# Both factor rows of a gated-DeltaNet gram in one PSUM bank and one step, and the work around the grams in another order

**Trace summary.** The page is one execution under the profiler, slowest core; times in us unless marked ns, Lnnn a source line. Parts: engine busy times, 40 slices in busy tenths (PEclk is TensorE's granted clock), DMA queues, the critical chain, the costliest instruction groups (busy, mean ns, idle before and its releaser), DMA issues.

```text
span 377.3 us, 5434 instructions; the slowest of 8 cores (372.5 to 377.3 us)
## 1 busy us (share of the span) xinstructions
PE 330.1 (87%) x2248; PEld 203.1 (54%) x2248; DVE 168.4 (45%) x402; ACT 107.3 (28%) x184; POOL 0.2 (0%) x4
## 2 busy tenths in 40 slices
PE   2999998899899949599968899999987899999764
PEld 1777784676546635478855668477553233333111
DVE  1443346949996482774582545352445111010100
ACT  2346715264253504502230222721311001010100
POOL 0000000000000000000000000000000000000000
PEclk9999999999999979699998999999999999999998
DMA  7999991625565915030229994660899999999992
GB/s 139 288 281 331 305 331 45 222 113 221 178 244 199 314 70 222 0 113 14 100 72 293 325 339 202 192 231 25 258 311 350 338 334 340 341 345 337 340 336 76
DMA packets 13545, 86.00 MB, mean 228 GB/s; under 512 B 1616, under 2 KB 1616, under 8 KB 4176
## 3 DMA queue, kind: packets, MB, share of 16 engines
q1 hardware_dynamic: 13520, 85.65, 68.3%
HBM read 85.38 MB, written 0.26 MB: 227 GB/s over the span
## 4 chain that ended last, share of the span: by engine, by line
PE 58%; DVE 18%; DMA 13%; ACT 5%; issue 3%; SPq 2%; DVEq 0%; ACTq 0%
PE dense L675 18%; DMA late_ring<-in_stream 9%; PE dense L584 6%; PE dense L585 5%; PE dense L586 5%; DMA ring<-in_stream 4%; DVE conv_kv L1439 2%; DVE w_lo L1358 2%; PE mixer L703 2%; PE mixer L974 2%; PE mixer L675 2%; PE mixer L692 2%; PE mixer L889 2%; SPq L546 1%; PE mixer L709 1%
## 5 line engine op out<-in xcount | busy, mean ns | idle before, releaser
L1358 DVE TENSOR_TENSOR w_lo<-ring,w_hi 128x1024 fp32r<-128x1024 f32 x23 | 27.9, 1222 | 29.0 <-ACT w_hi L1048 28.6
L584 PE MATMUL dense<-hT,w_hi 128*128 128x512 f32 x88 | 35.6, 405 | 2.8 <-DVE mixers L1296 1.4
L675 PE MATMUL dense<-late_ring,slab_G 128*64 128x512 f32 x144 | 33.4, 598 | 5.2 <-DMA late_ring<-in_stream 5.2
L586 PE MATMUL dense<-hT,w_lo 128*128 128x512 f32 x88 | 34.3, 390 | 0.0
L585 PE MATMUL dense<-hT,w_hi 128*128 128x512 f32 x88 | 34.3, 390 | 0.0
L1048 ACT ACTIVATE w_hi<-ring 128x1024 fp32r<-128x1024 f32 (+1 forms) x24 | 24.2, 1017 | 21.0 <-DMA ring<-in_stream 12.1
L675 PEld LDWEIGHTS dense<-late_ring,slab_G 128*64 128x64 f32 x144 | 9.5, 136 | 25.7 <-issue 16.1
L584 PEld LDWEIGHTS dense<-hT,w_hi 128*128 128x128 f32 x88 | 16.5, 188 | 12.3 <-issue 6.1
L586 PEld LDWEIGHTS dense<-hT,w_lo 128*128 128x128 f32 x88 | 16.5, 188 | 3.6
L585 PEld LDWEIGHTS dense<-hT,w_hi 128*128 128x128 f32 x88 | 16.5, 188 | 3.3 <-issue 0.2
L675 PE MATMUL dense<-mixers,slab_G 128*64 128x512 f32 x80 | 17.8, 594 | 0.3 <-DVE slab_G L1641 0.3
(11 more groups left out here) (277 smaller groups left out, 500.8 us busy)
## 6 DMA issues: line engine op xcount, KB each, us to landing
ring<-in_stream SPq DMA_DIRECT2D x36, 1024.0 KB, 9.9
late_ring<-in_stream SPq DMA_DIRECT2D x26, 1024.0 KB, 16.9
mixers<-in_stream SPq DMA_DIRECT2D x10, 1024.0 KB, 18.4
ring<-in_stream SPq DMA_DIRECT2D x4, 512.0 KB, 13.7
slab_G<-in_x SPq DMA_DIRECT2D x2, 1024.0 KB, 22.9
mixers<-in_x_T SPq DMA_DIRECT2D x3, 512.0 KB, 12.9
mixers<-in_mem_T SPq DMA_DIRECT2D x1, 1024.0 KB, 28.8
slab_G<-in_mem SPq DMA_DIRECT2D x1, 1024.0 KB, 28.5
```

What stands on the lines that cost most here:

```text
L584: pe.matmul(dst, lhs[0], rhs[0], start=first, stop=False)
L586: return pe.matmul(dst, lhs[1], rhs[0], start=False, stop=last)
L675: ins = pe.matmul(bank[half_rows(half), 0:n], a, w[:, k, half * n:(half + 1) * n], start=first, stop=last)
L1358: dve.tensor_tensor(low, raw, high.bitcast(F32), ALU.subtract).then_inc(S["low"], 1)
```

**Timings so far.**

| | us |
|---|---|
| median of 3 runs | 380.97 (379.48 to 414.94) |
| the profiled execution | 379.12 |
| its span, slowest core | 377.3 (cores 372.5 to 377.3) |
| PE busy in the span | 330.1 (87%) |
| DVE busy | 168.4 (45%) |
| ACT busy | 107.3 (28%) |
| DMA queue q1 | 68.3% of 16 engines, 85.65 MB |

**Reference program.**

```python
h = rms_norm(x, norm1_g)                                  # x: 512 x 1024
gdn_qkv, gdn_z, gdn_a, gdn_b, sb_qkv, mem_q, gate_logits = split(h @ w_in)
# A: gated DeltaNet, chunks of 64 tokens, 4 heads of 128
gq, gk, gv = silu(causal_dwconv(gdn_qkv)); gq, gk l2-normed; beta = sigmoid(gdn_b); g = log decay
gc = cumsum(g) within a chunk
decay = exp(where(causal, gc[i] - gc[j], -inf))
lower = where(strict, (beta * k) @ k.T * decay, 0)        # 64 x 64 per chunk and head
t_inv = inverse(eye + lower)
u = t_inv @ (beta * v); w = t_inv @ (beta * k * exp(gc))
per chunk: v_new = u - w @ S; o = (q * exp(gc)) @ S + (q k.T * decay) @ v_new; S = S * exp(gc_last) + k_dec.T @ v_new
# B: stick-breaking attention on sb q, k, v.   C: softmax attention of mem_q on rms_norm(mem) @ w_mem_kv
mix = sum_i sigmoid(gate_i) * (branch_i @ W_br_i);  x += mix @ w_o
x += relu(rms_norm(x) @ w_up)^2 @ w_down                  # w_up 1024 x 4096
```

**Modification.** The beta row gets columns of its own: with the 256 columns of the decay row it fills one bank, and `gdn_gram` writes both rows ahead of one signal. The step `gdn_beta`, its two semaphores and VectorE's wait for it are gone. `own_rows` moves from the rows' bank pa[1] to the upper half of pa[2], the bank of gram 3, and ScalarE's Exp of it waits for the gram; VectorE's wait for that Exp moves from behind the subtraction to ahead of the product with the gram. The masks become a step `spread` behind `gdn_gram` 3. `memk_norms` goes behind the gate_mem piece, `memk_T` 0 and 1 behind gram 1, `silu` 1 ahead of it; q_silu goes ahead of gram 3. `solve_rows` stands two sbv pieces earlier, which now follow it. own_gram goes behind inv_P 0 1, the first gate_sb piece behind inv_X 1 0. At the end of gdnv, two of the `split_mem` and `q_scale` go behind gdnv's last pieces, and `q_T` behind gdnq's. q_rows takes row 7 of the slab instead of row 8, which q_copy holds until then. No instruction of the computation is added or taken away.

```diff
 FILLER = ["gate_mem", "memv", "memv", "memv", "memv", "gate_mem", "memv", "memv", "memv", "memv"] + ["sbv"] * 16 + [
-    "z", "own_gram", "z", "q_sums", "q_norms", "gate_sb", "mem_scores", "gate_sb",
+    "z", "z", "own_gram", "q_sums", "q_norms", "gate_sb", "mem_scores", "gate_sb",
 FILLED = [
-    0, 0, 3, 1, 1, 1, 1, 2, 1, 1, 2, 1, 1, 2,
-    3, 0, 6, 1, 1, 0, 1, 0, 0,
-    0, 1, 1, 1, 0, 1, 3, 1, 0, 0, 0, 0,
+    0, 1, 3, 2, 1, 1, 1, 2, 2, 2, 1,
+    2, 0, 8, 1, 0, 0, 0, 1,
+    0, 1, 1, 1, 0, 1, 1, 3, 1, 0, 0, 0, 0,
...
-    for k in range(KT // 2, KT):
+    for k in range(KT // 2, 3 * KT // 4):
         step("split_mem", k)
-    dense(2)
+    dense_to("gdnv")
+    for k in range(3 * KT // 4, KT):
+        step("split_mem", k)
     step("q_scale")
-    dense_to("gdnv")
     for j in range(2):
         step("conv_taps", H + j)
-    dense(1)
+    dense_to("gdnq")
     step("q_T")
-    dense_to("gdnq")
...
-    steps = [(name, t) for t in range(TT) for name in ("gdn_gram", "gdn_beta")]
-    steps[7:7] = [("q_silu",)]
-    steps[4:4] = [("q_conv",)]
-    steps[2:2] = [("memk_T", m) for m in range(MT)] + [("silu", 1)]
-    steps[1:1] = [("memk_norms",)]
+    steps = [(name, t) for t in range(TT) for name in ("gdn_gram",)]
+    steps[1:] = [("memk_norms",), ("silu", 1), ("gdn_gram", 1)] + [("memk_T", m) for m in range(MT)] + \
+        [("q_conv",), ("gdn_gram", 2), ("q_silu",), ("gdn_gram", 3), ("spread",)]
...
-        own_rows = pa[1][:, 256:512].rearrange("p (h d) -> p h d", h=H)
+        own_rows = pa[2][:, 256:512].rearrange("p (h d) -> p h d", h=H)
+        def chunk_cols(bank, half):
+            return bank[:, half * 256:(half + 1) * 256].rearrange("p (h d) -> p h d", h=H)
...
-        q_rows = slab_T[0:QIN, 8, :]
+        q_rows = slab_T[0:QIN, 7, :]
...
-                    rows, gram = pac[3 - 2 * (t % 2)], pac[2 * (t % 2)]
+                    rows, gram = pa[3 - 2 * (t % 2)], pac[2 * (t % 2)]
...
-                    ins = factor_rows(rows, gcum[:, t, :])
+                    factor_rows(chunk_cols(rows, 0), gcum[:, t, :])
+                    factor_rows(chunk_cols(rows, 1), bb[:, t, :]).then_inc(S["g_bcast"], 1)
...
-                    ins.then_inc(S["g_bcast"], 1)
...
-                elif what == "gdn_beta":
-                    t = i[0]
-                    pe.wait_ge(S["g_rows_read"], t + 1)
-                    factor_rows(pac[3 - 2 * (t % 2)], bb[:, t, :]).then_inc(S["g_beta_row"], 1)
...
-                    if part:
-                        act.wait_ge(S["silu_done"], 2)
-                        for n, m in enumerate(spread):
...
+                elif what == "spread":
+                    act.wait_ge(S["silu_done"], 2)
+                    for n, m in enumerate(spread):
...
                     if t == TT - 1:
+                        act.wait_ge(S["g_grams"], TT)
                         act.activation(g_eg, own_rows, ACT.Exp).then_inc(S["own_decays"], 1)
...
                     ins.then_inc(S["g_decay_sub"], 1)
-                    dve.wait_ge(S["g_decay_sub"], t + 1)
-                    if t == TT - 1:
-                        dve.wait_ge(S["own_decays"], 1)
-                    dve.sem_inc(S["g_rows_read"], 1)
                     dve.wait_ge(S["g_decay"], t + 1)
...
-                    dve.wait_ge(S["g_beta_row"], t + 1)
-                    link(dve.tensor_tensor(lower, g_decayed, rows, ALU.mult))
+                    link(dve.tensor_tensor(lower, g_decayed, beta_rows, ALU.mult))
                     dve.wait_ge(S["g_grams"], t + 1)
+                    if t == TT - 1:
+                        dve.wait_ge(S["own_decays"], 1)
                     link(dve.tensor_tensor(lower, lower, gram, ALU.mult))
```

More of the change, by code:

```diff
@@ L436, in hybrid_layer_core @@
             mem_scored mem_max mem_exp mem_prob mem_T_done mem_probs_T mem_oT o_mem z_tanh g_bcast g_grams
-            g_beta_row g_decay_sub g_decay g_rows_read g_lower_done own_gram own_decays g_own_products g_q_dec
+            g_decay_sub g_decay g_lower_done own_gram own_decays g_own_products g_q_dec
             g_kT_done g_vT_done g_k_scaled g_v_scaled inv_T_done inv_T_ready inv_X_done inv_X_copied
@@ L1142, in _ @@
                        .then_inc(S["tanh_done"], 1)
-                    if part:
-                        act.wait_ge(S["silu_done"], 2)
-                        for n, m in enumerate(spread):
[L1146 to L1149, removed]
+                elif what == "spread":
+                    act.wait_ge(S["silu_done"], 2)
+                    for n, m in enumerate(spread):
+                        shifted = ident.rearrange("p (b r) -> p r b", r=BLOCK)[:, n * H:(n + 1) * H, :]
+                        act.activation(m.rearrange("p r (b c) -> p r b c", c=BLOCK),
+                                       shifted.unsqueeze(3).to_broadcast([P, H, P // BLOCK, BLOCK]), ACT.Copy)\
+                           .then_inc(S["spread_made"], 1)
                 elif what == "k_squares":
@@ L1532, in _ @@
                     t = i[0]
-                    rows, gram = pac[3 - 2 * (t % 2)], pac[2 * (t % 2)]
+                    rows, beta_rows = (chunk_cols(pa[3 - 2 * (t % 2)], half) for half in range(2))
+                    gram = pac[2 * (t % 2)]
                     if t == 0:
```

**Estimate beforehand.** The end was taken to hang on one gate_gdn piece releasing about 108 us of transfers, delayed by TensorE's waits and slow clock; 16.4 + 1.6 + 0.3 = 18.3 us off the 377.3 us span gave forecast 361.5 us, range 357 to 368.

**Effect.** Faster: a run takes 4.7% less time than it did.

The changed kernel takes 363.11 us (median, 362.44 to 363.40) against 381.72 us for the kernel before beside it (379.48 to 414.94): a ratio of 0.9529, interval 0.9479 to 0.9578. The forecast was 361.5, range 357 to 368. The profiled execution took 363.21 us. (In some executions here a pair of cores or a whole die works at a lower granted clock and the time grows; the ratios leave such executions out, and where too few others were left I compare the spans of the undisturbed cores, those with a mean granted clock of 0.97 or more.)

What follows compares the result with a forecast made beforehand.

Steps and rivals of the forecast that it cites:

- The tail hangs on one piece: Last 107.8 us of transfers wait for the third gate_gdn piece on TensorE; an earlier piece makes the end earlier, one for one.
- gdnv's end: Two memory splits and q_scale go behind the gdnv evacuations: gdnq starts earlier, q_T waits 1.1 us, gate_mem starts 0.6 us earlier.
- Gram 0 and gram 1: VectorE's 3.80 us beta wait and TensorE's 5.2 us memk_T 0 wait go; new waits 0.75 (tanh) and 0.65 us (memk_T 1).
- Grams 2 and 3: VectorE ends gram 3 at 161.7, masks end at 160.7, sbv pieces at 162.1; solve_rows starts at 162.2 us against 178.52.
- The solve: From solve_rows to inv_T 0 stays 18.2 us, fixed by VectorE; eight pieces instead of six fill it, no 2.99 us wait.
- Clock behind it 1.6, order 0.3: Behind inv_T 0: 1.6 us from no slow clock after the removed wait, 0.3 from reordering own_gram and z.
- the walk: Step-by-step timing of the three engine queues through the changed order, with row durations; inv_T 0 at 180.4 us, 16.4 earlier.
- the sum: Total gain at the gate_gdn piece and the end: 16.4 at inv_T 0, clock 1.6, order 0.3, giving 18.3 us.
- New wait: Rival: a new wait of 3 us or more in the dense stretch, where VectorE is full; 365 to 368 us, chance 0.22.
- Tail that stays: Rival: the last 33 transfers are paced by something other than the gate_gdn piece; about 379 us, chance 0.05.
- Half clock between gram 0 and inv_T 0: Rival: TensorE falls to half clock in these 56 us through spread short waits; half the stretch gives 389.5 us, chance 0.03.
- other-way sum of 19.6: Cross-check of the gain: waits 12.5, clock 6.8, gdnq 0.6, beta steps 0.8, order 0.3, less new waits 0.75 and 0.65.

Runs made afterwards that it cites:

- tail_early: Changed kernel with the third gate_gdn piece ahead of sb_out instead of behind gdn_uw 2; 365.83 us median, no ratio; 357.21 us with all cores undisturbed.
- masks_early: Changed kernel with the four spreading masks back behind silu 1, ahead of gram 1; 369.76 us, ratio 0.9724 to the kernel before.
- undo_solve: Changed kernel with solve_rows again two sbv pieces later, so six pieces and not eight lie behind it; 365.10 us, ratio 0.9606 to the kernel before.
- after_again: The changed kernel as it is, run again as the measure for further runs on the same chip; 367.66 us (361.55 to 377.46), no ratio.

**Why the prediction held, and which step missed.**

**The tail hangs on one piece: right.** Again 107.8 us at 322 GB/s as in the earlier trace rows, and it moved with the release. tail_early moved that one piece alone and the end followed, by 4 of the 7.5 us, until `o_sb` held it.

**gdnv's end: right.** 0.6 predicted, 0.7 measured by the stretch and by its undoing. The q_T wait is there with 1.14 us (1.1 predicted), and no wait is left before gdnq, where 1.46 stood.

**Gram 0 and gram 1: right.** Before's core 7 begins the ab piece 1.15 us later than the changed kernel's core 4; with that added, gram 0 begins at 123.7 (123.8), gram 1's rows at 135.6 behind a wait of 0.79 for the tanh (0.75 predicted). No memk_T 0 wait. The memk_T 1 wait is 0.97 us, not 0.65. masks_early shows what the cover of the masks is worth: 7.4 us if they stand where they stood.

**Grams 2 and 3: right, 1.3 us too long.** solve_rows at 160.9 by that clock, where the walk had 162.2. From gram 0 to solve_rows the slowest cores before and after differ by 16.9 us where the walk had 15.7, and 0.9 of that is chance: the slowest core before needed 54.10, the median 53.15. Gram 3's rows came 0.9 us ahead of the walk, the rest is its pieces and its rows, each a little shorter than I took them. VectorE ended gram 3 0.4 us ahead of solve_rows, ScalarE its masks 1.3 us ahead, so the order has the small margins that were said.

**The solve: right.** 18.26 us as before, no wait but 0.3; undo_solve brings the 3.0 us back.

**"Clock behind it 1.6, order 0.3": wrong.** This term of the sum was to make inv_T 0's 16.4 into 18.3 at the gate_gdn piece. In the medians of the cores the stretch is 66.7 before and 66.6 after: the term is 0.1, not 1.9. Before, the clock fell right behind the 2.99 us wait, on core 7 in the earlier trace rows and on all others; the sum took the wait away and the fall with it. But in the profiled execution it falls all the same on 7 of 8 cores: on five of them some 7 us behind inv_T 0, behind the waits of 1.48 and 0.56 us among short matmuls, on cores 0 and 4 at 14 to 16 us, behind a gap at "issue". Core 4:

```profile
182.90 0.68 PE L694 MATMUL mixer<-slab_G 64*64 64x64 f32 x16 [1.48 <-DVE conv_kv L1585]
184.14 1.09 PE L705 MATMUL mixer<-const,conv_kv 128*64 128x128 f32 x16 [0.56 <-ACT slab_G L1224]
...
189.29 0.68 PE L694 MATMUL mixer<-slab_G 64*64 64x64 f32 x16 [0.48 <-ACT slab_G L1224]
...
192.17 0.94 PE L937 MATMUL mixer<-slab_G 64*128 64x64 f32 x10 [1.02 <-issue]
```

The price of a fall was right, 1.6 in the sum: on the five cores it gives back 1.5 us (66.6 against the 65.1 of an unfallen pass in after_again). On cores 0 and 4, with the gap at "issue" besides, it is 3.9 and 4.3. Before, 66.7 less one fall of 1.6 is the same 65.1, so the 0.3 for the order isn't there either. That is in the main why the slowest core gained 15.9 us (377.3 to 361.4) and the median core 17.5. The Trainium skill, "TensorE: Matmul & The Clock Gate", Part 1: The HAM clock gate, ties the half rate to idle time; the sum took one long wait for the only cause, and these rows show a fall without one.

**The sum, from the slowest core before to the slowest after.** 1.15 us of earlier start (chance, not forecast), 0.7 from gdnv's end, 16.9 to solve_rows (54.10 to 37.16), nothing in the solve, minus 2.7 from inv_T 0 to the release, minus 0.2 in the tail: 15.9 us, where the sum had 0.6 + 15.7 + 0 + 1.9 + 0 = 18.3 (rounded). The miss of 4.6 behind inv_T 0 is half hidden by 1.2 of the walk and 1.15 of the start, and that much of the good number is luck. The profiled execution was forecast at 360.8 and took 363.2; the changed kernel's median lies 1.6 us over the 361.5.

**What would show it.** No wait over 1.5 us between 99 and 200 us: held, at 1.48. solve_rows 161 to 164: missed by a little, 159.7, or 160.9 by before's core. inv_T 0 179 to 183: missed at 178.0, held at 179.1 by before's core. PEclk 9: missed in one slice. The fifth unit near 245 us: 247.3 on the slowest core, 244.8 in the median. The beta product without a gap, and a tail of 108 us: held.

**The rivals.** New wait: none. Tail that stays: no. Half clock between gram 0 and inv_T 0: the first of the stretches above shows 1.00 from 97 to 178 us. But the mechanism of this rival, a fall without a long wait, did come behind inv_T 0, at 1.5 us a fall; it had been set aside because no wait in the walk was long. The other-way sum of 19.6 booked the same 1.6 and is further off.

**What to carry to other kernels.**

Find the block that ends last and what releases it, and count only what reaches that release: here 107.8 us of transfers hung on one TensorE piece, and moving that piece brought 4 us more, until the next signal held them. A small step is priced by what is queued behind it on its engine: 2.19 us of masks made a wait of 6.90 us through the tanh behind them. Don't book back the clock lost behind a wait that you remove unless the stretch behind it is dense (behind inv_T 0, among short waits, the fall came back on 7 of 8 cores), and don't add up parts of a change that cure the same wait.

**What was unexpected of the hardware.**

The granted clock fell to about half for some us (0.83 over 10 us, 0.61 over 8.7) with no wait over 1.5 us ahead of it on 6 of the 7 cores of the first profile (core 0 stood 2.10 us at "issue"), and not on all cores of one execution: on 7, 4 and 6 of 8 cores in three profiles of one and the same kernel.

TensorE stood 1.02 us (core 4), 2.10 us (core 0) and 0.71 us (core 2) at "issue" in front of one and the same line, L937, while the DMA share was 0.92 to 1.01, and not at all on other cores. In the three profiles of the changed kernel none of the 15 cores with an early fall, which reach this line 1.5 us later, stood there, and 8 of the other 9 did, for 0.20 to 2.10 us. What it stood for was not tried and stays open.

In tail_early two cores had a granted clock of 0.81 from about 285 us to the end while the other two of their die and the whole other die had 1.00; core 0, then core 2:

```profile
290.00:320.00 30.00, 30.00 (x120) 9.86 (x118) 2.14 (x6) 1.58 (x4) 0.00 (x0) 0.81 1.00 335
```

```profile
290.00:320.00 30.00, 30.00 (x144) 10.40 (x142) 3.25 (x7) 2.56 (x5) 0.00 (x0) 1.00 1.00 338
```

In the same 30 us core 0 gets through 120 matmuls, core 2 through 144. The Trainium skill, "TensorE: Matmul & The Clock Gate", Part 1: The HAM clock gate, has a limit of 13/16 of the full rate for a whole die under dense load; the share agrees (0.81), that it takes the whole die does not in this execution.
